# Expert keys of a product-key expert layer: all 128 "u" products as one 512-column and one 256-column matmul per chunk, with ScalarE and VectorE adding the two halves

### What does this kernel compute?

```python
def peer_ffn(xn, w_q, sub_keys, u, v):
    ...
    s = jnp.einsum('thpd,hpnd->thpn', q, sub_keys).astype(jnp.float32)
    s_top, i_top = lax.top_k(s, PEER_TOPK)
    ...
    best_s, pos = lax.top_k(cand_s, PEER_TOPK)
    ids = jnp.take_along_axis(cand_i, pos, axis=-1).reshape(T, PEER_HEADS * PEER_TOPK)
    gates = jax.nn.softmax(best_s, axis=-1).reshape(T, PEER_HEADS * PEER_TOPK)
    ...
        act = jax.nn.gelu(jnp.einsum('td,ted->te', x_c, u[ids_c]), approximate=False)
        return jnp.einsum('te,ted->td', g_c.astype(x_c.dtype) * act, v[ids_c])
```

### What was edited?

Every u key takes the wide form. For keys 0 to 119 ScalarE first copies the second half of the bank (the `uh*xl` products) to SBUF (`copy_cross`), and VectorE adds it to the first half; keys 120 to 127 keep VectorE's reduction over both halves. Each `gelu` now reads the sum instead of the bank, and comes behind the high split. The low part is made by one instruction of 1024 elements instead of two of 512. The 50 routing parts come every second key (last at key 99) instead of two in three keys (last at key 74), the last batch of gates is cut in two (the final one at key 103, before at key 78), the staging of the sparse part moves from key 88 to key 108, and the weave of the sixteen routed tokens from keys 92 to 101 to keys 107 to 115. GpSimd's first read of the map also waits for the sum of key 119. The four-key loop of TensorE runs to key 103 instead of 79.

```diff
-BATCHES = ((0, 0, 1), (0, 1, 3), (0, 3, 5), (0, 5, PH), (1, 0, 3), (1, 3, PH))
+BATCHES = ((0, 0, 1), (0, 1, 3), (0, 3, 5), (0, 5, PH), (1, 0, 3), (1, 3, 5), (1, 5, PH))
-HALVES = 0
-WEAVE = 92
-WIDE0 = 80
+WEAVE = 107
+AIDED = KEYS - 8
+LATE_TMP = 108
-ROUTE0 = 95
+ROUTE0 = 109
+STAGE_KEY = 108
...
         def part_key(n):
-            return -(-3 * (n - PARTS0 + 1) // 2) - 1
+            return 2 * (n - PARTS0 + 1) - 1
...
-                if j == 88:
+                if j == STAGE_KEY:
                     sp.wait_ge(s_stg, 1)
...
             pool.wait_ge(s_sst, 64)
+            pool.wait_ge(s_us, AIDED)
...
+            def copy_cross(j):
+                act.wait_ge(s_um, j + 1)
+                if j >= 2:
+                    act.wait_ge(s_us, j - 1)
+                nc.scalar.activation(cross_copy(j), ubank(j)[:, T:2 * T], ACT.Copy).then_inc(s_uc, 1)
+
             def gelu(j):
-                if j < WIDE0:
-                    act.wait_ge(s_um, j + 1)
-                    u = ubank(j)
-                else:
-                    act.wait_ge(s_us, j - WIDE0 + 1)
-                    u = acc[:, j % 2]
+                act.wait_ge(s_us, j + 1)
+                u = acc[:, j % 2]
...
-                if j < WIDE0:
-                    gelu(j)
+                if j < AIDED:
+                    copy_cross(j)
                 if j < KEYS - 4:
                     split_high(j % 4, landed, (s_um, j + 1), s_uh)
                 elif j < KEYS - 1:
                     split_high(j % 4, landed, (s_um, j + 1), s_vh, second=True)
-                if j >= WIDE0:
-                    gelu(j)
+                gelu(j)
...
             def wide_sum(j):
-                dve.wait_ge(s_um, j + 1)
-                if j >= WIDE0 + 2:
+                if j >= 2:
                     dve.wait_ge(s_ua, j - 1)
-                V.tensor_reduce(acc[:, j % 2, 0:T], ubank(j)[:].rearrange("p (a t) -> p t a", a=2), X, ALU.add).then_inc(s_us, 1)
+                if j < AIDED:
+                    dve.wait_ge(s_uc, j + 1)
+                    V.tensor_tensor(acc[:, j % 2, 0:T], ubank(j)[:, 0:T], cross_copy(j), ALU.add).then_inc(s_us, 1)
+                else:
+                    dve.wait_ge(s_um, j + 1)
+                    V.tensor_reduce(acc[:, j % 2, 0:T], ubank(j)[:].rearrange("p (a t) -> p t a", a=2), X, ALU.add).then_inc(s_us, 1)
...
                 for c in range(DC):
-                    pe.matmul(dst, uh[:, c], xt[:, c, 0], start=(c == 0), stop=False)
-                    pe.matmul(dst, uh[:, c], xt[:, c, 1], start=False, stop=False)
-                    last = pe.matmul(dst, ul[:, c], xt[:, c, 0], start=False, stop=(c == DC - 1))
+                    pe.matmul(dst, uh[:, c], flat(xt[:, c]), start=(c == 0), stop=False, skip_group_check=True)
+                    last = pe.matmul(dst[:, 0:T], ul[:, c], xt[:, c, 0], start=False, stop=(c == DC - 1), skip_group_check=True)
                 last.then_inc(s_um, 1)
...
-            with pe.Fori(1, WIDE0 // 4) as it:
+            with pe.Fori(1, WEAVE // 4) as it:
                 for k in range(4):
                     pe.wait_ge(s_ul, it * 4 + (k + 1))
-                    pe.wait_ge(s_ua, it * 4 + (k - 3))
-                    u_key(k, bank[k][:, 0:T])
+                    pe.wait_ge(s_us, it * 4 + (k - 3))
+                    u_key(k, bank[k][:])
```

More of the change, by code:

```diff
@@ L145, in build @@
         sel = at("sel", m + 4352, [NS])
+        xprod = [at("xprod", 112 * K, [2, T]), at("xprod_late", m + 2304, [2, T])]
         wblk = at("wblk", m + 1280, [2, WBK, WT])
@@ L232, in build @@
         s_fold, s_shift = sem("s_sparse_folded"), sem("s_sparse_shifted")
-        s_us = sem("s_u_halves_added")
+        s_us, s_uc = sem("s_u_halves_added"), sem("s_u_cross_copied")
         s_stg, s_sst, s_sbk, s_ix = (sem(n) for n in (
@@ L296, in build, with cross_copy @@
         wm = wmap.rearrange("(i j t) o -> i j (t o)", i=KEYS, t=WT)
+        def cross_copy(j):
+            return xprod[j >= LATE_TMP][:, j % 2]
         def ubank(j):
@@ L379, in _ @@
                                          near[t0:t0 + nt, :].rearrange("t (r c) -> t r c", c=nc_)).then_inc(s_sst, 16)
-                if j == 96:
+                if j == STAGE_KEY + 6:
                     sp.wait_ge(s_sst, 64)
@@ L1143, in split_low @@
                                 ALU.subtract).then_inc(ready, 1)
[L1145 to L1151, removed]
             def best16(src, work, k):
@@ L1287, in wide_sum @@
             def wide_sum(j):
-                dve.wait_ge(s_um, j + 1)
-                if j >= WIDE0 + 2:
+                if j >= 2:
                     dve.wait_ge(s_ua, j - 1)
-                V.tensor_reduce(acc[:, j % 2, 0:T], ubank(j)[:].rearrange("p (a t) -> p t a", a=2), X, ALU.add).then_inc(s_us, 1)
+                if j < AIDED:
[4 more added lines that the diff above has]
+                    V.tensor_reduce(acc[:, j % 2, 0:T], ubank(j)[:].rearrange("p (a t) -> p t a", a=2), X, ALU.add).then_inc(s_us, 1)
             parts, batches = PARTS0, EARLY
             for j in range(KEYS):
[L1295 to L1299, removed]
+                wide_sum(j)
+                if j < KEYS - 4:
                     split_low(j % 4, s_ul, (s_uh, j + 5))
@@ L1633, in _ @@
                 pe.wait_ge(s_ke, 5 + k)
-                u_key(k, ubank(k)[:, 0:T])
+                u_key(k, ubank(k)[:])
                 if k == 0:
                     key_scores(PH - 1)
-            with pe.Fori(1, WIDE0 // 4) as it:
+            with pe.Fori(1, WEAVE // 4) as it:
                 for k in range(4):
                     pe.wait_ge(s_ul, it * 4 + (k + 1))
-                    pe.wait_ge(s_ua, it * 4 + (k - 3))
-                    u_key(k, bank[k][:, 0:T])
+                    pe.wait_ge(s_us, it * 4 + (k - 3))
+                    u_key(k, bank[k][:])
             def route(g):
@@ L1652, in route @@
                 last.then_inc(s_gm, 1)
[L1654 to L1662, removed]
-                pe.wait_ge(s_ul, j + 1)
[L1664 to L1668, removed]
+            for j in range(WEAVE // 4 * 4, KEYS):
+                pe.wait_ge(s_ul, j + 1)
+                pe.wait_ge(s_us, j - 3)
+                u_key(j % 4, ubank(j)[:])
                 if j == WEAVE:
@@ L1685, in v_key @@
                     if first and c >= 4:
-                        pe.wait_ge(s_us, KEYS - WIDE0 - 7 + c)
+                        pe.wait_ge(s_us, KEYS - 7 + c)
                     if first and c == 1:
```

### Where does the old version spend its time?

One profiled execution on the slowest core, in us unless ns is written; L12 is line 12 of the kernel. 1 busy time (PEld: TensorE's weight loads), 2 busy tenths in 40 slices (PEclk: granted clock), 3 DMA queues, 4 the chain that ended last, 5 costly groups with the idle time before them and its releaser, 6 DMA issues.

```text
span 970.0 us, 18017 instructions
## 1 busy us (share of the span) xinstructions
PE 959.7 (99%) x6807; PEld 918.2 (95%) x6807; DVE 808.9 (83%) x1575; ACT 542.7 (56%) x953; POOL 491.0 (51%) x315
## 2 busy tenths in 40 slices
PE   8999999999999999999999999999999999999997
PEld 8898799999999999999998888889999999999997
DVE  5988776456999999999988787768898899989987
ACT  7775456546555555554465565555555555555556
POOL 1001001001488888888888888827478882333310
PEclk9999999999999999999999999999999999999999
DMA  9699764534537787878778878878999999999992
GB/s 317 217 318 323 255 231 160 188 90 152 194 67 205 165 225 168 214 170 203 204 192 208 193 181 185 204 201 305 331 359 336 339 354 378 351 372 343 391 326 98
DMA packets 134265, 235.61 MB, mean 243 GB/s; under 512 B 38624, under 2 KB 87520, under 8 KB 133824
## 3 DMA queue, kind: packets, MB, share of 16 engines
q1 hardware_dynamic: 97552, 208.66, 64.2%
q0 software_dynamic: 36224, 25.70, 14.3%
q10 hardware_dynamic: 432, 0.57, 0.2%
HBM read 216.38 MB, written 17.97 MB: 242 GB/s over the span
## 4 chain that ended last, share of the span: by engine, by line
PE 54%; POOL 32%; issue 7%; DVE 3%; DMA 2%; ACT 1%; ACTq 0%; POOLq 0%; DVEq 0%
POOL wmap L478 32%; PE acc L1693 11%; PE bank L1693 11%; PE acc L1437 11%; PE bank L1694 5%; PE acc L1694 5%; PE acc L1419 4%; PE acc L1420 2%; PE acc L1423 1%; DVE wsp L891 1%; PE bank L1535 1%; DMA wblk<-wmap 1%; DMA wmap<-gate,widx 1%; PE bank L1390 1%; PE acc L1425 1%
## 5 line engine op out<-in xcount | busy, mean ns | idle before, releaser
L478 POOL DMA_INDIRECT wmap<-gate,widx x192 | 321.0, 1672 | 90.2 <-issue 59.4
L760 ACT ACTIVATE hl<-raw 128x1024 fp32r<-128x1024 f32 x192 | 202.8, 1058 | 86.9 <-PE bank L1659 41.6
L1142 DVE TENSOR_TENSOR hl<-raw,hl 128x1024 fp32r<-128x1024 f32 x99 | 120.9, 1221 | 24.9 <-ACT hl L760 24.6
L501 POOL DMA_INDIRECT vg<-v,idx_v x48 | 79.7, 1659 | 111.8 <-DVE acc_s L1283 90.8
L1626 PE MATMUL bank<-xt,hl 128*128 128x256 f32 x480 | 135.9, 283 | 0.0
L1627 PE MATMUL bank<-xt,hl 128*128 128x256 f32 x480 | 135.7, 283 | 0.0
L1628 PE MATMUL bank<-xt,hl 128*128 128x256 f32 x480 | 135.7, 283 | 0.0
L1149 DVE TENSOR_TENSOR hl<-raw,hl 128x512 fp32r<-128x512 f32 x186 | 119.4, 688 | 16.9 <-ACT hl L760 15.6
L1693 PE MATMUL bank<-whl,hl 128*128 128x416 f32 x380 | 121.0, 368 | 0.7 <-DVE acc L1291 0.7
L1693 PE MATMUL acc<-whl,hl 128*128 128x416 f32 x380 | 121.6, 370 | 0.1
L1658 PE MATMUL bank<-xt,hl 128*128 128x512 f32 x288 | 102.4, 399 | 0.0
(11 more groups left out here) (306 smaller groups left out, 2390.1 us busy)
## 6 DMA issues: line engine op xcount, KB each, us to landing
raw<-u_t SPq DMA_DIRECT2D x128, 512.0 KB, 4.6
raw<-v SPq DMA_DIRECT2D x128, 512.0 KB, 6.1
wmap<-zeros SPq DMA_DIRECT2D x6, 2048.0 KB, 11.6
wblk<-wmap SPq DMA_DIRECT2D x62, 192.0 KB, 6.3
wraw<-w_in SPq DMA_DIRECT2D x9, 1024.0 KB, 9.2
wraw<-w_pq SPq DMA_DIRECT2D x8, 1024.0 KB, 5.3
wraw<-w_ck SPq DMA_DIRECT2D x4, 1024.0 KB, 8.2
wraw<-w_cv SPq DMA_DIRECT2D x4, 1024.0 KB, 6.7
```

The source lines that it names most:

```text
L478: nc.gpsimd.indirect_dma_start(out=wmap, out_offset=bass.IndirectOffsetOnAxis(ap=set_ranks(widx, k)[:, h, r:r + 1], axis=0), in_=set_ranks ...
L760: nc.scalar.activation(eslot(k, 0, second), raw[:, k // 2, k % 2], ACT.Copy).then_inc(ready, 1)
L1142: V.tensor_tensor(eslot(k, 1, second), raw[:, k // 2, k % 2], eslot(k, 0, second).bitcast(F32), ALU.subtract).then_inc(ready, 1)
```

### What were the times without the change?

| what | value |
|---|---|
| time, median of 3 | 970.8 us |
| span of the profiled execution | 970.0 us |
| busy: TensorE, VectorE, ScalarE, GpSimd | 959.7, 808.9, 542.7, 491.0 us |
| 300 to 350 us: TensorE, VectorE, ScalarE busy | 50.00, 48.03, 27.76 of 50 us |
| 600 to 650 us: TensorE, VectorE, ScalarE busy | 50.00, 35.86, 25.27 of 50 us |
| granted clock of TensorE | 1.00 in every stretch from 190 us to 700 us |
| chain of waits that ended last | TensorE 54%, GpSimd 32% (of it the scatter on line 478: 32%) |
| 256-column u matmuls | first at 281 us, last narrow key ends at 511 us, last wide key at 650 us |

### Did it help?

The kernel now needs 1.5% more time.

The changed kernel takes 985.4 us (median of 6 runs, 984.5 to 990.0) beside 971.8 us for the kernel before; the ratio is 1.015 with a 95% interval of 1.0127 to 1.0172. It is slower by about 14 us. The profiled execution after has a span of 987.9 us, 17.9 us more than the one before.

A forecast was written before the change was run, and what follows sets the result against it. It took the u keys on TensorE and GpSimd's map as ending together: about 4 us gained on the keys, mostly lost waiting for the map, about 0.5 us left, giving 970.2 us, between 966.5 and 973.5 us.

The forecast's parts named there:

- Price of a wide key: TensorE, u keys: eight chunks cost 2.81 us wide against 2.87 us narrow, about 4 us gained over the 80 changed keys.
- The map bounds the start of the v keys, so the gain doesn't arrive: Before the first v matmul: TensorE ends its u keys near 647 us, waits some 4 us; about 0.5 us gain left.
- The scatter keeps its pace: GpSimd among the u keys: all 192 scatters stay, the last 24 counted at 1.97 us each, ending at about 634.3 us.
- The last batch of gates comes in time: Last 24 scatters: ready at key 103, about 579 us; GpSimd comes to them at about 587 us and should not starve.
- VectorE stays under a key's 2.8 us and the buffers take up its bursts: VectorE, u keys: at most 0.47 us added per key, some 2.2 us given back; just under 2.82 us, four buffers absorb bursts.
- The strongest way to the slower side: VectorE paces keys at 2.95 us, last gates late, v keys 4 to 5 us later: 975 us; chance of slower 0.20.

### Why was the prediction wrong?

The main cause, with its numbers: the change made two chains late that meet at the first v matmul, and each by 12 to 14 us. The first v matmul started at 664.4 us instead of 650.6 us; the u keys ended last, and the map was about 1.5 us ahead of them (an estimate, from 4.1 us between the first weighing and the first v matmul in the kernel before). The map was late because low parts of 1024 elements in one VectorE instruction stretch GpSimd's indirect DMAs: put alone into the kernel before, they raised the time from 971.2 to 1014.7 us and the mean scatter from 1672 to 1913 ns. In the changed kernel the scatters took 9.2 us more in all, and GpSimd waited 2.6 us for the last gates. The u keys were late because VectorE and ScalarE waited for each other at every key, so that each of the five batches of gates made among them stopped TensorE; with one stop of 1.8 us more, from a load held up by the late staging, that was 9.2 us of waits for low parts and some 5 us of lost clock. With both mended (low parts in halves, gelu one key later) the kernel took 976.3 us, and with the staging of the sparse part moved from key 108 to key 112 as well, behind the last gates, 972.0 us, the time of the kernel before. Either mend alone left it at 991.3 or 992.1 us, more than the 985.4 us of the changed kernel.

The sum for the u keys, from their first matmul (281.1 us before, 281.2 us after) to the first v matmul: the wide form gives 80 x (2.865 - 2.826) = 3.1 us; the stops cost 9.2 us for low parts and 0.7 us for a one-hot block; restarting after eleven stops about 0.16 us each, 1.8 us; three stretches of 10 us at a mean granted clock of 0.83 5.1 us. That is 13.7 us more, and 13.8 us were measured (383.3 against 369.5 us).

Step by step:

- **Price of a wide key: right in kind, a little too good.** Eight chunks were read as 2.87 us narrow and 2.81 us wide, from one key each; 2.865 and 2.826 us hold over many keys. The forecast gain of about 4 us over 80 keys was 3.1 us.
- **The map bounds the start of the v keys, so the gain doesn't arrive: right as a mechanism for the kernel without stops, and shown there, but not what bound the changed kernel.** With both mends and the moved staging, the u keys ended 2.9 us earlier than before and TensorE waited 1.3 us for the map, where some 4 us were forecast; the first v matmul came 1.6 us earlier than before, and the ratio was 1.0005 (0.9994 to 1.0017). In the changed kernel itself TensorE did not wait for the map. That the forecast of 970.2 us lies close to the 972.0 us of this mended kernel does not make it right for the one that it was made for.
- **The scatter keeps its pace: wrong.** The prediction counted 192 scatters at the old rate and took the unhalved low part for a small gift to VectorE (measured, 1.23 us against 1.29 us in halves). It was the dearest part of the change. The signs were in the trace before: with a low part in halves most scatters took 1.55 us, some forty of the 192 took 1.9 to 2.1 us, and the prediction did not ask what decided between the two. On its own the whole low part cost 43.5 us. A scatter that starts within a low part is longer by nearly the time that the low part still has to run: 2.05 us with 0.62 us left, 2.53 us with 1.10 us left. Within a reduction of 0.69 us with one input it stays at 1.55 us, within a comparison of 0.69 us with two SBUF inputs it takes up to 2.06 us. The Trainium skill, "SBUF — State Buffer", section "Who interferes with whom", says that a VectorE instruction with two SBUF inputs contends with a GpSimd instruction that reads SBUF; its section "Summary: rules for kernel authors" says that the one issued second is fully blocked until the first finishes. The traces agree: a scatter reads its gates and indices from SBUF, the low part reads two SBUF tensors, and the scatter that starts 0.13 us into a low part of 1.23 us grows from 1.55 to 2.53 us.
- **The last batch of gates comes in time: wrong.** It was put at 579 us and GpSimd at 587 us. GpSimd issued its first scatter of that batch at 598.6 us after a wait of 2.55 us. Of the 19 us that the gates came late, 12 are the stops and the clock of the keys ahead: key 103 ended at 588.2 us, and at 576.2 us in the kernel without stops. About 4 are the size of the sum, as the gates were ready at 583 us even there, and the rest is VectorE running behind. With the scatters fast again and the stops left in, this wait was 22.5 us.
- **VectorE stays under a key's 2.8 us and the buffers take up its bursts: wrong.** The load was near enough: with both mends and the moved staging VectorE was busy for 280.8 of the 292 us from 281 to 573 us, and no key stopped. The order was overlooked. ScalarE's gelu of a key waits for VectorE's sum, and the next copy and high part stand behind that gelu. The sum in turn stands behind a routing part. VectorE therefore can't work far ahead: a low part was ready less than 0.1 to 3.3 us before its key, and a batch of gates with a routing part takes 4.0 us (334.3 to 338.3 us). With gelu one key later the lead was 1.1 to 5.7 us up to key 107, and no key waited for a low part. Returning keys 0 to 79 to the narrow form, with the low parts in halves, took the time from 991.3 to 976.7 us and removed the stops of the batches made among the narrow keys; the one behind the last batch, among wide keys, stayed with 1.05 us.
- **Late staging: missed.** The load queue waits at key 108 for the last gates, made at key 103. With both other causes mended, moving it to key 112 took the median from 976.3 to 972.0 us. A stop of 1.9 us and a stretch at a clock of 0.83 went, the u keys ended 3.7 us earlier and the first v matmul came 2.2 us earlier (648.9 against 651.2 us). The rest lies among the v keys, where the profiled run with the late staging had a stop of 3.9 us; that the staging causes that stop is not shown.
- **The strongest way to the slower side** had the right two ingredients, VectorE's pace and late gates, but at 4 to 5 us and a chance of 0.20. It had neither the stretched scatter nor the clock: behind each of three gaps of 1.77 to 2.17 us in TensorE's stream 1.7 us were lost at the lower clock.

What stays open: the changed kernel's profiled execution loses 4.1 us among the v keys, by a stop of 2.4 us at 751 us and the clock behind it. VectorE stood idle for 5.96 us there in the sparse sum (ahead of line 1283). The profile names no releaser; in the program that instruction waits for a row that GpSimd gathers, so the gathers are the likely cause, which is not shown. The kernel with the halves alone and the one with both mends show a like stop at 792 and 777 us (3.2 and 3.9 us), the one with the moved staging none of that length. Its trigger was not tried.

### What carries over to other kernels?

When a VectorE instruction with two SBUF inputs is made longer beside a stream of GpSimd's indirect DMAs, look at the durations of those DMAs, not at VectorE's saving: here 0.06 us saved a key cost 43.5 us in all, in the kernel that had this change alone. When two engines exchange a result in both directions for each tile, ask for each queue which wait stands ahead of the work for the next tile; a consumer moved one tile later restored the lead without any work removed. When two chains meet, test mends alone and together: here each alone lost 6 to 7 us, and both together gained 9.

### What did the runs show of the hardware?

- An indirect DMA of GpSimd took 1.55 us when it started within a VectorE instruction that reads at most one SBUF tensor (79 cases within a reduction of 0.69 us), and nearly always when it started within none. When it started within one that reads two, it was longer by nearly the time left of that instruction: 2.05 us with 0.62 us left, 2.29 us with 0.86 us, 2.53 us with 1.10 us. Low parts of 512 elements therefore gave mostly 1.55 us and up to about 2.0 us, those of 1024 elements up to 2.5 us. With keys of 2.82 us and low parts of 1024 elements it locked into their rhythm, one scatter a key (starts at 615.37, 618.19, 621.02 us), and once those low parts had ended it was back at 1.55 us (from 646.43 us on).
- TensorE's granted clock was 1.00 through all u keys without a stop. In the changed kernel it stayed there after stops of 1.06 us and less; behind stops of 1.77, 1.90 and 2.17 us it read 0.83 over 10 us. In the kernel with low parts in halves alone stops of 1.91 us at 341 us and 1.85 us at 412 us left it at 1.00, so the length of one stop does not settle it.
